# Expert products as three fp32r products of high and low halves, fed from a ring of 8 KB weight rows

**Trace summary.** How to read it: one execution, slowest core, us unless ns; L and a number is a source line. 1 busy time by engine, 2 the same in 40 slices (tenths; PEclk the granted TensorE clock), 3 DMA queues, 4 the chain that set the end, 5 groups by cost and what they waited for, 6 DMA issues and landing times. The chain is left out here.

```text
span 3190.2 us, 32747 instructions
## 1 busy us (share of the span) xinstructions
PE 2683.6 (84%) x11807; PEld 1828.9 (57%) x11807; DVE 1095.7 (34%) x1258; ACT 466.9 (15%) x1145; POOL 630.2 (20%) x381
## 2 busy tenths in 40 slices
PE   3999997899698889949999597897379999999980
PEld 2999997788655555536666485555134444444430
DVE  3445401325566765633323342153301111111114
ACT  2111111011012222222122003111000000000001
POOL 4222322103453444311111220010200000000003
PEclk7999998889899999969999798997689999999995
DMA  4223324415642233144331462131368878888844
GB/s 142 61 81 103 127 82 167 133 41 161 179 145 81 87 105 107 57 153 128 97 90 52 131 161 93 40 106 51 123 225 309 315 296 307 314 300 302 314 159 166
DMA packets 353099, 485.84 MB, mean 152 GB/s; under 512 B 28284, under 2 KB 232692, under 8 KB 350876
## 3 DMA queue, kind: packets, MB, share of 16 engines
q1 hardware_dynamic: 263684, 315.45, 30.4%
q10 hardware_dynamic: 76592, 125.11, 10.8%
q0 software_dynamic: 12736, 44.12, 3.8%
HBM read 378.92 MB, written 108.13 MB: 153 GB/s over the span
## 5 line engine op out<-in xcount | busy, mean ns | idle before, releaser
L174 PE MATMUL ps<-x_high,wring 128*128 128x344 f32 x816 | 264.5, 324 | 22.2 <-POOL wring L168 17.1
L176 PE MATMUL ps<-x_high,wring 128*128 128x344 f32 x816 | 262.0, 321 | 0.0
L175 PE MATMUL ps<-x_low,wring 128*128 128x344 f32 x816 | 260.8, 320 | 0.0
L1340 PE MATMUL ps<-y_all,w_down 128*128 128x344 f32 x768 | 252.1, 465 | 5.7 <-issue 5.3
L2621 PE MATMUL ps<-expert_gate,own_xt 128*128 128x512 f32 x512 | 230.4, 603 | 23.8 <-issue 22.2
L961 PE MATMUL ps<-x_turned,gate_w 128*128 128x344 f32 x768 | 234.0, 458 | 8.8 <-ACTq L1041 8.8
L2639 PE MATMUL ps<-own_wd,own_ht 128*128 128x512 f32 x512 | 227.7, 597 | 12.7 <-issue 10.8
L2621 PE MATMUL ps<-expert_up,own_xt 128*128 128x512 f32 x512 | 224.9, 592 | 0.0
L961 PEld LDWEIGHTS ps<-x_turned,gate_w 128*128 128x128 f32 x768 | 147.1, 192 | 102.8 <-issue 21.4
L174 PE MATMUL ps<-z_weights,x_high 128*128 128x256 f32 x576 | 174.4, 303 | 19.3 <-POOL z_weights L168 18.7
L1340 PEld LDWEIGHTS ps<-y_all,w_down 128*128 128x128 f32 x768 | 136.6, 191 | 78.3 <-issue 27.9
(11 more groups left out here) (431 smaller groups left out, 4208.6 us busy)
## 6 DMA issues: line engine op xcount, KB each, us to landing
expert_gate<-in_w_e_gate SPq DMA_DIRECT2D x32, 2048.0 KB, 9.2
expert_up<-in_w_e_up SPq DMA_DIRECT2D x32, 2048.0 KB, 14.1
own_wd<-in_w_e_down ACTq DMA_DIRECT2D x32, 2048.0 KB, 9.7
w_raw<-in_w_in SPq DMA_DIRECT2D x34, 512.0 KB, 4.9
moe_rows<-own_y ACTq DMA_DIRECT2D x32, 512.0 KB, 10.4
xb_rows<-conv_rows POOLq DMA_DIRECT2D x20, 512.0 KB, 5.8
ssd_xb<-xb_rows SPq DMA_DIRECT2D x8, 1280.0 KB, 9.3
gate_cols<-gate_out SPq DMA_DIRECT2D x48, 172.0 KB
```

The costliest lines, as they stand in the source:

```text
L174: pe.matmul(out, r(lhs[1]), r(rhs[1]), start=start, stop=False)
L175: pe.matmul(out, r(lhs[1]), r(rhs[0]), start=False, stop=False)
L176: return pe.matmul(out, r(lhs[0]), r(rhs[1]), start=False, stop=stop)
L1340: last = pe.matmul(ps[:, 2 + (par + part) % 2, 0:NW], wd[:, par, kk], y[:, kk, part * NW:(part + 1) * NW], start=(kk == 0), stop=(kk == XT ...
```

**Timings so far.**

| | before |
|---|---|
| time, median of 3 (lowest to highest) | 3204.89 us (3195.31 to 3207.54) |
| span of the profiled execution | 3190.2 us |
| TensorE / VectorE / ScalarE / GpSimd busy, whole span | 84% / 34% / 15% / 20% |
| from 2600 to 2800 us (expert stage): TensorE, VectorE, ScalarE, GpSimd busy | 188.3, 26.6, 10.2, 8.4 us of 200 |
| same stretch: granted clock, DMA share, GB/s | 1.00, 0.82, 302 |
| expert products in the whole span (L2621 gate, L2621 up, L2639), busy | 230.4, 224.9, 227.7 us, 512 recorded matmuls each |
| GpSimd subtraction of 128x1024 into fp32r (L168), mean | 2420 ns |
| first gate product, last own_y copy | 2333.1 us, 3103.6 us |

**Reference program.**

```python
def expert_mlp(args):
    xk, e = args
    return (jax.nn.silu(xk @ w_gate[e]) * (xk @ w_up[e])) @ w_down[e]

yb = lax.map(expert_mlp, (xb, block_e)).reshape(-1, D_MODEL)
contrib = yb[dest].astype(jnp.float32) * gate.reshape(-1)[order][:, None]
return jax.ops.segment_sum(contrib, tok_sorted, num_segments=t).astype(xf.dtype)
```

**Change tried.** Every operand of an expert product is split in two fp32r halves: high is x rounded to fp32r, low is x - high. A product becomes three fp32r matmuls, low*high' and high*high' and high*low'. The three matrices of an expert come as six pieces of 1 MB (128 partitions of 2,048 elements, 8 KB in one row of DRAM), all on SyncE's queue, through a ring of four raw buffers. ScalarE makes each piece's high half, VectorE subtracts for three quarters of the low half and GpSimd for one quarter. So that a partition's row is contiguous, element p*8+k of the model width stands where k*128+p stood (p*4+k for the expert width), which makes the norm's scaling, the h product and the routing weights strided. In the prefetch ahead of the stage, 4 MB of raw pieces stand where 8 MB of gate and up weights stood. TensorE's order in a cycle is gate(i), transposes of h(i-1), up(i), transposes of x(i+1), down(i-1). The buffers of x, h and the split pieces are single.

```diff
# rms_tiles, for the norm ahead of the experts
-                last = dve.tensor_scalar(xn[:, t % 2, :], x[:, t, :], rs[:, t:t + 1], None, ALU.mult)
...
+                    spread = xn[:, t % 2, :].rearrange("p (k c) -> p c k", k=KD)
+                    dve.tensor_scalar(spread, x[:, t, :].rearrange("p (c k) -> p c k", k=KD), rs[:, t:t + 1], None, ALU.mult)
                     dve.drain()
-                    last = dve.tensor_tensor(xn[:, t % 2, :], xn[:, t % 2, :], gtok, ALU.mult)
+                    last = dve.tensor_tensor(spread, spread, gtok.rearrange("p (c k) -> p c k", k=KD), ALU.mult)
# expert_blocks
+PIECE = 2048
+PIECES = 6
+RAW = 4
...
+def expert_piece(e, n, q):
+
+    name, part = (("w_e_gate", q), ("w_e_up", q - 2), ("w_e_down", q - 4))[q // 2]
+    w = e.a[name][0][bass.ds(n, 1)]
+    if q < 4:
+        return w.rearrange("o (p k) c -> p (o k) c", k=KD)[:, 4 * part:4 * part + 4, :]
+    return w.rearrange("o (p k) c -> p (o k) c", k=KE)[:, 2 * part:2 * part + 2, :]
...
+        w = [sb(f"w{q}", [P, 2, PIECE]) for q in range(PIECES)]
...
+        xt = sb("xt", [P, 2, KD, P])
...
+        slot = lambda par, q: (2 * par + q) % RAW
+        use = lambda par, q, m: m * 3 + (6 * par + q) // RAW
# SyncE
+                def load(g, r, n, q):
+                    sp.wait_ge(s["low_dve"], g + (1 - RAW))
+                    sp.wait_ge(s["low_pool"], g + (1 - RAW))
...
+                    sp.dma_start(dst, expert_piece(e, n, q)).then_inc(raw_ready[r], 16)
+
+                def cycle(i, par, m):
+                    last = isinstance(i, int) and i == LAST
+                    if not last:
+                        sp.wait_ge(s["turned"], i)
+                        load_index(i + 1, 1 - par)
+                    for q in range(PIECES):
+                        load(i * PIECES + q, slot(par, q), i if q < 4 else i + (-1), q)
# GpSimd
+                def low(g, r, q):
+                    pool.wait_ge(s["w_high"], g + 1)
+                    take_low(pool, w[q][:, 0, DVE_SHARE:], raw[:, r, DVE_SHARE:], w[q][:, 1, DVE_SHARE:]).then_inc(s["low_pool"], 1)
# TensorE
+                def columns(i, q0, bank):
+                    for part in range(2):
+                        q = q0 + part
+                        piece_ready(i * PIECES + q)
+                        rhs = w[q][:, :, :].rearrange("p j (k c) -> p j k c", k=4)
+                        for k in range(4):
+                            kk = 4 * part + k
+                            last = split_product(pe, ps[:, bank, :], [xt[:, j, kk] for j in range(2)], [rhs[:, j, k] for j in range(2)],
+                                                 start=(kk == 0), stop=(kk == KD - 1))
+                        last.then_inc(s["used"], 1)
...
+                def down(n, g):
+                    pe.wait_ge(s["ht_high"], n + 2)
+                    pe.wait_ge(s["ht_low"], n + 2)
+                    pe.wait_ge(s["y_ready"], n + 1)
+                    for part in range(2):
+                        piece_ready(g + part)
...
+                def cycle(i, par, m):
+                    last = isinstance(i, int) and i == LAST
+                    gate(i)
+                    turn_h(i + (-1))
+                    up(i)
+                    if not last:
+                        turn(i + 1, 1 - par, m + par)
+                    down(i + (-1), i * PIECES + 4)
# ScalarE
+                def high(g, r, u, q, first=False, behind=PIECES):
+                    act.wait_ge(raw_ready[r], u * 16 + 16)
+                    if not first:
+                        act.wait_ge(s["used"], g + (1 - behind))
+                    act.activation(w[q][:, 1, :].bitcast(F32R), raw[:, r, :], ACT.Copy).then_inc(s["w_high"], 1)
...
+                def cycle(i, par, m, start=False):
+                    last = isinstance(i, int) and i == LAST
+                    for q in (2, 3):
+                        high(i * PIECES + q, slot(par, q), use(par, q, m), q)
+                    if not start:
+                        out(i + (-2), par)
+                    silu(i)
+                    h_high(i + (-1))
+                    for q in (4, 5):
+                        high(i * PIECES + q, slot(par, q), use(par, q, m), q)
+                    if not last:
+                        turned_high(i + 1)
+                        for q in range(2):
+                            high(i * PIECES + (PIECES + q), slot(1 - par, q), use(1 - par, q, m + par), q)
...
+                for part in range(2):
+                    high(count * PIECES + part, part, count * PIECES // RAW, 4 + part, behind=2)
# VectorE
+                def low(g, r, q):
+                    dve.wait_ge(s["w_high"], g + 1)
+                    take_low(dve, w[q][:, 0, 0:DVE_SHARE], raw[:, r, 0:DVE_SHARE], w[q][:, 1, 0:DVE_SHARE]).then_inc(s["low_dve"], 1)
...
+                def cycle(i, par, m):
+                    last = isinstance(i, int) and i == LAST
+                    for q in (2, 3):
+                        low(i * PIECES + q, slot(par, q), q)
+                    h_low(i + (-1))
+                    for q in (4, 5):
+                        low(i * PIECES + q, slot(par, q), q)
+                    product(i)
+                    if not last:
+                        turned_low(i + 1)
+                        for q in range(2):
+                            low(i * PIECES + (PIECES + q), slot(1 - par, q), q)
+                    rows(i + (-1), 1 - par, m + (par - 1), i * PIECES + PIECES)
# moe, the prefetch
-        first = [(dst[:, n], src, wg_ready[n]) for n in range(2) for dst, src in zip((wg, wu), expert_weights(e, n, ("w_e_gate", "w_e_up")))]
+        first = [(raw[:, r, :].rearrange("p (k c) -> p k c", k=4), expert_piece(e, 0, r), raw_ready[r]) for r in range(RAW)]
```

More of the change, by code:

```diff
@@ L2548, in expert_blocks @@
     s = {n: e.sem(f"{name}_{n}") for n in names}
     two = lambda n: [e.sem(f"{name}_{n}{i}") for i in range(2)]
-    wd_ready, idx_ready, x_ready, stored = two("wd_ready"), two("idx_ready"), two("x_ready"), two("stored")
-    KE = DE // P
+    idx_ready, x_ready, stored = two("idx_ready"), two("x_ready"), two("stored")
+    LAST = count - 1
+    DVE_SHARE = 3 * PIECE // 4
     with ExitStack() as st:
         sb = lambda n, sh, dt=F32: st.enter_context(nc.sbuf_tensor(f"{name}_{n}", sh, dt))
-        wd = sb("wd", [P, 2, KE, D])
+        w = [sb(f"w{q}", [P, 2, PIECE]) for q in range(PIECES)]
@@ L2555, in expert_blocks @@
         idx = [sb(f"idx{i}", [P, 1], I32) for i in range(2)]
         xg = [sb(f"x{i}", [P, D]) for i in range(2)]
-        xt = sb("xt", [P, KD, P])
+        xt = sb("xt", [P, 2, KD, P])
         act_g = sb("silu", [P, DE])
-        h = sb("h", [P, 2, DE])
+        h = sb("h", [P, DE])
         ht = sb("ht", [P, 2, KE, P])
         y = sb("y", [P, 2, D])
[L2563 to L2567, removed]
+        slot = lambda par, q: (2 * par + q) % RAW
@@ L2569, in expert_blocks, with cycles @@
+        use = lambda par, q, m: m * 3 + (6 * par + q) // RAW
+        def cycles(eng, step):
+            with eng.Fori(0, count // 2 - 1) as j:
+                step(j * 2 + 1, 1, j)
+                step(j * 2 + 2, 0, j + 1)
+            step(LAST, 1, count // 2 - 1)
         with nc.Block() as block:
@@ L2575, in _ @@
+                def cycle(i, par, m):
[5 more added lines that the diff above has]
+                        load(i * PIECES + q, slot(par, q), i if q < 4 else i + (-1), q)
                 load_index(0, 0)
                 load_index(1, 1)
[L2577 to L2583, removed]
+                for r in range(2):
+                    sp.wait_ge(raw_ready[r], 16)
+                    sp.sem_inc(raw_ready[r], 16)
@@ L2585, in _ @@
+                cycles(sp, cycle)
+                for part in range(2):
+                    load(count * PIECES + part, part, LAST, 4 + part)
             @block.gpsimd
             def _(pool):
[L2587 to L2592, removed]
-                    pool.indirect_dma_start(xg[b][:, :], None, e.xm_rows, bass.IndirectOffsetOnAxis(ap=idx[b][:, 0:1], axis=0)).then_inc(x_ready[b], 16)
-                    pool.wait_ge(x_ready[b], i * 16 + 16)
-                    pool.sem_inc(s["idx_free"], 1)
@@ L2596, in _, with gather @@
-                in_pairs(pool, gather)
+                def gather(n, b):
+                    pool.indirect_dma_start(xg[b][:, :], None, e.xm_rows, bass.IndirectOffsetOnAxis(ap=idx[b][:, 0:1], axis=0)).then_inc(x_ready[b], 16)
+                def low(g, r, q):
[3 more added lines that the diff above has]
+                    last = isinstance(i, int) and i == LAST
+                    for q in range(2, PIECES):
+                        low(i * PIECES + q, slot(par, q), q)
+                    if not last:
+                        follow(i, par, m)
@@ new lines, in follow @@
+                def follow(i, par, m):
+                    if not (isinstance(i, int) and i == LAST - 1):
+                        pool.wait_ge(idx_ready[par], m * 16 + 32)
```

(176 more changed lines are left out.)

70 lines of the change are left out of this document (29 added, 41 removed).

**Estimate beforehand.** TensorE bounds the expert stage at 24.0 us an expert; at 19.5 us, 31 intervals save 140 us and about 15 us are given back: 3205 - 140 + 15 = 3080 us, 8 times in 10 between 3040 and 3135 us.

**After the run.** Faster: a run takes 3.4% less time than it did.

The changed kernel takes 3089.53 us (median of 4, 3078.22 to 3098.21) against 3206.22 us of the kernel before in the same runs: ratio 0.9655, 95% interval 0.9615 to 0.9695, faster by 3.5%. The forecast was 3080 us. The profiled execution has a span of 3096.6 us and is the longest of the four. All ratios here, with their intervals, leave out executions over 1.5% longer than the shortest of the same kernel; only two are, both with short rows.

A forecast was written before the change was run, and what follows sets the result against it.

The forecast's parts named there:

- TensorE's need: Expert stage: 72 fp32r matmuls take 16.3 us, with transposes and handovers 18.5 us an expert.
- The small gaps: Expert stage: the ring of four 1 MB pieces leaves small gaps, so 19.5 us an expert is taken.
- off the path: Splitting in the expert stage doesn't set the pace: ScalarE 15 us, VectorE 14.6 us, GpSimd about 7.3 us.
- The transfers: Expert stage: weights, gathered and stored data need about 18 to 18.7 us an expert at 395 to 415 GB/s.
- Both limits nearly coincide: Expert stage: TensorE's 18.5 us an expert and the transfers' 18 to 18.7 us are nearly equal.
- The giveback: About 15 us lost to splitting the first pieces, late splitting of the last down pieces and the norm's strided scaling.
- The way to a slower kernel: Expert stage: piece hand-offs in series pace an expert at, say, 25.5 us, about 3265 us in all; slower: 0.04.

The follow-up runs named there:

- half the bytes: The changed kernel, but inside the expert loop each piece loads only its first half, 0.5 MB in 4 KB rows: 3036.85 us, ratio 0.9502.
- VectorE alone: The changed kernel, but VectorE subtracts for the whole of each piece's low half and GpSimd only signals: 3055.56 us, ratio 0.9561.

**Why the prediction was right, and where its steps missed.**

**Main cause: TensorE needs less time for an expert.** In float32 an expert's 24 products are 48 recorded matmuls about 0.44 us apart, 21.3 us; as three fp32r matmuls each they are 72 at 0.233 us, 16.8 us. TensorE was the limit before: with 8 KB rows and the products left in float32 the expert stage kept its pace of 23.77 us an expert exactly, while the whole change brought it to 20.42 us, and to 19.94 us in a second profile of the same kernel. Over 31 intervals that is 104 and 119 us, and the medians differ by 117 us. The Trainium skill, "FP8 and Floating Point Precision", section "TensorE Precision Notes", says that true FP32 takes 4 passes through the array, and the trace agrees in size: 0.88 us for a float32 product of 512 columns against 0.23 us for an fp32r matmul, so three of these cost about 0.8 of one of those.

**TensorE's need, right.** The forecast counted 18.5 us an expert with transposes and hand-overs. With half of the subtraction left out TensorE was busy for 200 of 200 us at 18.16 us an expert.

**The small gaps, undersized: this is the term that missed.** The forecast took 19.5 us an expert, 1.0 us above TensorE; measured are 19.94 to 20.42 us, 1.8 to 2.3 us above the 18.16 us. Two readings of rows failed. First, GpSimd was put at 7.3 us an expert and VectorE at 14.6 us, from rows in which each ran mostly without the other; together they took 14.6 us (6 x 2.44) and 17.8 us (6 x 2.27 and 4.2). Second, the splitting was called off the path because every engine had time to spare. But a raw buffer comes free only when both have subtracted from it, so late subtractions make late loads. In the first of the two profiles a buffer was held for 13.4 us on average, from the issue of its load to the end of the later subtraction, and its next load was issued 0.15 us after that. Six pieces an expert through four buffers at that rate are 6 / 4 x 13.57 = 20.4 us, the pace. With a ring of six buffers, and the same bytes and splitting, the pace fell to 18.81 us (18.70 us in every expert but the first), the waits for loads vanished and the time was 3041 us. With half the subtraction it fell to 18.16 us, with half the bytes to 18.86 us. So the ring of four was the cause of 1.1 to 1.6 us of the 1.8 to 2.3 us, and the 0.6 us left with six buffers go with GpSimd, which was then busy for 190.7 us of 200.

**The transfers, right in size.** "Both limits nearly coincide" was right: at 18.16 us an expert the DMA moved 405 GB/s at a share of 1.01. (7.34 MB at the forecast's 395 to 415 GB/s are 17.7 to 18.6 us and not 18 to 18.7, a slip without effect.) The estimate of 395 to 415 GB/s was reasoned from the length of a row, and no run supports that part: the changed kernel with 2 and 4 KB rows in its loads took 3037 to 3088 us and ran at 20.02 us an expert in its profile, no slower than with 8 KB rows. Whether short rows would also reach 405 GB/s isn't shown. The Trainium skill, "HBM Reference", section "Specifications (TRN2)", puts a core that streams alone at about 425 GB/s, and each of two that stream from one memory at about 358. The 405 GB/s here lie between the two, 5% below the first, and the 360 GB/s of the changed kernel, which lie near the second, were no such limit.

**The giveback, too large.** I had forecast 15 us. The norm's strided scaling did cost 10.1 us (21.1 to 31.2 us from its first tile's scaling to its last) and the tail 3.3 us from the last h product to the last output copy. But the routing products start 1.5 us after the norm's last transposes instead of 10.5 us, as SyncE issues 4 MB of 8 KB rows in 2.4 us instead of 8 MB of 2 KB rows in 11.6 us. From the norm's first square to the first h product the kernel takes 137.9 us against 140.1 us, so in all about 1 us is given back. I had also put all 31 intervals at 24.0 us; the first took 16.84 us, as no down products fall into it (7.1 us in the next one), so the saving was overstated by 7 us.

The sum closes so: 3080 us, and 31 x 0.92 = 28 us for the pace, and 7 us for the first interval, less 14 us of giveback, is 3101 us against the 3098 us of the execution profiled first. With the pace of the second profile it is 3087 us against the 3064 us of that execution, of which 18 us are an earlier start of the norm ahead of the experts, in code that is the same. The prediction's time and range held, but partly by luck: a giveback that was too large stood against gaps that were too small.

**The way to a slower kernel** (hand-offs in series at 25.5 us an expert) didn't come: the longest single wait of TensorE for a split half was 2.2 us.

**What to carry to other kernels.**

When a ring feeds a splitting or casting step, count how long a buffer is held, from the issue of its load to the last reader, and compare the pace of the pieces with held time divided by buffers (13.6 us / 4 = 3.4 us a piece here). Engines that are 85% busy and a DMA share of 0.96 don't show it, while two more buffers do (from 19.3 to 21.7 us an expert, uneven, to an even 18.7 us here). Before you give GpSimd a part of a two-input elementwise operation that VectorE runs at the same time, try it without: here the kernel then took 3056 us instead of 3089 us. A float32 product can be worth replacing by three fp32r ones where, as here, the trace shows TensorE busy for 94% of a stage and the other engines nearly idle.

**What the runs showed of the hardware that I had not expected.**

- **GpSimd and VectorE take turns.** A subtraction of 1,536 elements on VectorE takes 1.76 us when it starts first, and one of 512 on GpSimd that starts 0.05 us later then takes 2.86 us. Where VectorE's started while GpSimd was still at its gather, GpSimd's next two took 2.53 us together and VectorE's one took 4.45 us (the first of the two that the row of 7.22 us merges; the second took 2.84 us), as the timelines of the kernel after show:

```profile
2848.64 1.76 DVE L168 TENSOR_TENSOR own_w<-expert_raw,own_w 128x1536 fp32r<-128x1536 f32 x1 [1.95 <-ACT own_w L2745]
...
2852.38 7.22 DVE L168 TENSOR_TENSOR own_w<-expert_raw,own_w 128x1536 fp32r<-128x1536 f32 x2
```

```profile
2848.69 2.86 POOL L168 TENSOR_TENSOR own_w<-expert_raw,own_w 128x512 fp32r<-128x512 f32 x1 [0.84 <-ACT own_w L2745]
2851.70 0.95 POOL L2623 DMA_INDIRECT own_x<-xm_rows,own_idx  x1 [0.16 <-issue]
2852.68 2.53 POOL L168 TENSOR_TENSOR own_w<-expert_raw,own_w 128x512 fp32r<-128x512 f32 x2
```

The Trainium skill, "SBUF — State Buffer", section "SBUF: two separate sides", describes the port pair they share as a lock that one instruction holds to its end, also between a VectorE operation with two SBUF inputs and a GpSimd one that reads SBUF. The durations fit that: 2.86 us is 1.3 us and most of VectorE's 1.76 us, and 4.45 us is 1.76 us and GpSimd's 2.53 us to within 0.2 us.

- **A DMA share near 1 isn't a rate.** At a share of 0.96 the engines moved 363 GB/s, at 1.01 they moved 393 and 405 GB/s with the same rows. With half the bytes (rows of 4 KB) they moved 223 GB/s at 0.70, 319 GB/s for a full share. Which part of a packet's time is waiting isn't shown by any run.
- **Writes in strides of 512 bytes cost VectorE 1.6 to 1.8 times.** As the changed lines order the elements, neighbours land 128 floats apart. The norm's scaling went from 752 to 1348 ns, its product with g, which also reads in that stride, from 1225 to 1919 ns, and the h product from 686 to 1104 ns.
- **Some waits of 2 us are followed by a lower clock of TensorE.** In the first profile of the changed kernel four of the 45 stretches of 10 us between 2450 and 2900 us have a granted clock of 0.83, a mix of the levels of 1.2 and 2.4 GHz, and the others have 1.00. In each of the four TensorE had just waited 2.14 to 2.17 us for a half from VectorE, as in this row of its timeline. But a wait of 2.15 us at 2856.88 us had no such drop behind it, and with short rows one of 1.78 us had, so the runs show no length of wait at which the clock falls. With VectorE alone, where no wait was over 1.2 us, no stretch fell.

```profile
2592.89 0.50 PE L174 MATMUL ps<-own_w,own_xt 128*128 128x512 f32 x1 [2.17 <-DVE own_w L168]
```

The second profile has one such stretch, after a wait of 2.16 us. The three fewer drops can be part of the 0.5 us by which the two paces differ; no run shows how much.
